# Sigmoids of the gates moved ahead of two copies, and products of zeros around two attentions

**Trace summary.** One profiled execution on the slowest core, in us unless ns is written; L12 is line 12 of the kernel. 1 busy time (PEld: TensorE's weight loads), 2 busy tenths in 40 slices (PEclk: granted clock), 3 DMA queues, 4 the chain that ended last, 5 costly groups with the idle time before them and its releaser, 6 DMA issues. The chain is left out here.

```text
span 3782.8 us, 48048 instructions
## 1 busy us (share of the span) xinstructions
PE 3675.5 (97%) x20650; PEld 2723.7 (72%) x20650; DVE 714.1 (19%) x1588; ACT 521.1 (14%) x1277; POOL 168.6 (4%) x155
## 2 busy tenths in 40 slices
PE   8999999999999999999999989999999999999999
PEld 6756677776567676765775767568888888888886
DVE  1012300101410136331002462320110101101001
ACT  1012300101300133231102322210000000000000
POOL 0000000000000003010011130010000000000000
PEclk9998999999899999899999998999999999999999
DMA  6422143333234331134334112458778777777773
GB/s 275 167 108 78 67 163 137 141 159 135 78 139 167 127 114 56 47 139 175 134 145 164 45 56 79 176 200 298 272 278 296 272 286 288 275 298 274 286 288 145
DMA packets 57356, 664.53 MB, mean 176 GB/s; under 512 B 7904, under 2 KB 8544, under 8 KB 11520
## 3 DMA queue, kind: packets, MB, share of 16 engines
q1 hardware_dynamic: 52704, 651.25, 45.3%
q10 hardware_dynamic: 4512, 11.24, 0.8%
HBM read 661.42 MB, written 1.05 MB: 175 GB/s over the span
## 5 line engine op out<-in xcount | busy, mean ns | idle before, releaser
L3571 PEld LDWEIGHTS psum<-arena,ring 128*128 128x128 f32 x7168 | 834.7, 191 | 104.0 <-issue 102.4
L3571 PE MATMUL psum<-arena,ring 128*128 128x128 f32 x7168 | 836.4, 274 | 1.4 <-DVE arena L3697 1.4
L613 PE MATMUL psum<-xT_norm,ring 128*128 128x256 f32 x3520 | 773.4, 381 | 0.0
L613 PEld LDWEIGHTS psum<-xT_norm,ring 128*128 128x128 f32 x3520 | 672.1, 191 | 113.4 <-issue 23.9
L3579 PE MATMUL psum<-ring,arena 128*128 128x512 f32 x896 | 420.3, 593 | 0.0
L624 PE MATMUL psum<-ring,arena 128*128 128x512 f32 x880 | 386.6, 592 | 0.0
L624 PEld LDWEIGHTS psum<-ring,arena 128*128 128x128 f32 x880 | 167.2, 190 | 187.0 <-issue 184.2
L3692 DVE TENSOR_TENSOR arena<-arena,psum 128x128 f32<-128x128 f32 x224 | 64.9, 290 | 1083.1 <-ACT arena L3654 1083.1
L672 DVE TENSOR_TENSOR arena<-arena,psum 128x256 f32<-128x256 f32 x110 | 46.3, 421 | 1064.6 <-ACT arena L653 1064.6
L3579 PEld LDWEIGHTS psum<-ring,arena 128*128 128x128 f32 x896 | 153.6, 191 | 110.9 <-issue 110.9
L3654 ACT ACTIVATE arena<-psum 128x128 f32<-128x128 f32 x224 | 62.3, 278 | 1142.8 <-PE psum L3571 1142.8
(11 more groups left out here) (542 smaller groups left out, 2833.5 us busy)
## 6 DMA issues: line engine op xcount, KB each, us to landing
ring<-in_moe_w SPq DMA_DIRECT2D x224, 1536.0 KB, 6.2
ring<-in_ffn_w SPq DMA_DIRECT2D x50, 3072.0 KB, 10.1
ring<-in_merge_w SPq DMA_DIRECT2D x16, 2048.0 KB, 8.4
ring<-in_feat_w SPq DMA_DIRECT2D x12, 2048.0 KB, 8.1
ring<-in_ffn_w SPq DMA_DIRECT2D x15, 1024.0 KB, 9.8
ring<-in_ev_in_w SPq DMA_DIRECT2D x4, 2048.0 KB, 7.8
ring<-in_od_in_w SPq DMA_DIRECT2D x4, 2048.0 KB, 8.3
ring<-in_merge_w SPq DMA_DIRECT2D x8, 1024.0 KB, 11.7
```

Of the source, the lines that this page charges most:

```text
L613: last = pe.matmul(prog.psum[:, t, m * S:(m + 1) * S], wm[:, k, t * P:(t + 1) * P], prog.xT[:, k, :], start=(k == 0), stop=(k == KT - 1))
L3571: last = pe.matmul(psum[:, s % 2, x * P:(x + 1) * P], m[:, x, i, :], xg[:, i, :], start=(i == 0), stop=(i == KT - 1))
```

**Old kernel.**

- time, median of 3: 3791.98 us (3787.92 to 3794.32)
- the profiled execution's own time: 3784.64 us
- its span: 3782.8 us
- mean granted TensorE clock: 0.975
- TensorE matmul busy: 3675.5 us (97%)
- TensorE weight load busy: 2723.7 us (72%)
- VectorE busy: 714.1 us (19%)
- ScalarE busy: 521.1 us (14%)
- GpSimd busy: 168.6 us (4%)
- products of zeros in the two attentions (L825): 68
- even layer's attention, TensorE: 350.73 to 415.08 us
- odd layer's attention, TensorE: 994.42 to 1034.04 us

**Reference program.**

```python
z = rmsnorm(x, mix_norm) @ ev_w_in                 # queries, keys, values, gate logits
gates = sigmoid(gate_logits)                       # 12 heads x 3 branches
o = g[..., 0:1] * o_c + g[..., 1:2] * o_s + g[..., 2:3] * o_w
x = x + concat(gmlp, o) @ ev_w_out
```

```python
s = masked_softmax(q @ k.T * scale, mask); o = s @ v
x = x + concat(o_c, o_d) @ od_w_out
```

**Change tried.** A helper `stay_busy` issues n products of zeros, of the same form as those of `keep_busy`, into a bank that is free. It is called with 6 at the end of every `attention` (there are two), with 5 behind the last turn of the even mixer's first phase, and with 4 behind the last turn of the odd mixer's first phase. `keep_busy` now also runs in step `total`, ahead of the turn of the last group. In the even mixer ScalarE touches the sigmoid once on a constant (`prog.warm`) and takes the gates' sigmoids ahead of the copies `fill(8)` and `fill(10)`, no longer behind them.

```diff
+def stay_busy(prog, pe, bank, n):
+
+    zeros = prog.const("zero").bitcast(BF16)[:, 0:P]
+    for _ in range(n):
+        pe.matmul(prog.psum[:, bank, :], zeros, spread(zeros.unsqueeze(1), 4, P), start=True, stop=True)
+
@@ attention, tensor
             for i in range(total + 2):
                 if i < total:
                     score(i, groups[i])
-                if 1 <= i < total:
+                if 1 <= i <= total:
                     keep_busy(i)
                 if 1 <= i <= total:
                     turn(i - 1, groups[i - 1])
                 if i >= 2:
                     values(i - 2, groups[i - 2])
+            stay_busy(prog, pe, 0, 6)
@@ even_mixer, tensor
                 f = 6 + p
                 pe.wait_ge(turned_by[f % 2], (f - 4) // 2 + 1)
                 turn(4 + (p - 1), (lambda b: raw_pair(b, p), lambda b: rot_pair(b, p)))
+            stay_busy(prog, pe, 2, 5)
@@ even_mixer, scalar
             fill(6)
             act.wait_ge(bank_full, 9)
             act.activation(z[:, 0, VS:VS + 420], proj(4, 0), ACT.Copy).then_inc(z_scalar, 1)
-            fill(8)
-            fill(10)
+            act.activation(prog.warm, prog.ident[:, 0:1], ACT.Sigmoid)
             act.wait_ge(z_scalar, 6)
             act.wait_ge(z_vector, 4)
             act.activation(gates, z[:, :, GL:GL + 36], ACT.Sigmoid).then_inc(gate_ready, 1)
+            fill(8)
+            fill(10)
@@ odd_mixer, tensor
                     turn(4 + (f - 2) % 4, [lambda b, p=p: z[:, b, at + p * P:at + (p + 1) * P] for p in (2 * j, 2 * j + 1)])
+            pe.wait_ge(z_ready, 8)
+            stay_busy(prog, pe, 2, 4)
```

**Predicted.** Around both attentions of the first block, TensorE or a short ScalarE and VectorE chain sets the pace. Terms of 1.9, 0.7, 3.2, 3.4, 2.4 less 0.5 give 11.1 us, taken as 9: 3783 us, range 3777 to 3791.

**Effect.** The edit hardly moved the run time (-0.4%).

With the change the kernel took 3774.24 us in the median (3761.4 to 3788.75) against 3789.95 us (3773.46 to 3797.16) for the kernel before: 15.7 us less, a ratio of 0.996 with a 95% interval of 0.9951 to 0.997, or 11 to 19 us. The profiled executions took 3784.64 us before and 3774.67 us after, 10.0 us apart. The one of after lies within 0.5 us of its median; the one of before was 5.3 us quicker than its own.

What follows compares the result with a forecast made beforehand.

Steps and rivals of the forecast that it cites:

- The gates: Ahead of the first attention: with the sigmoid earlier, gate products end near 348.2 us, not 350.11 us; 1.9 us off.
- Values, transposes and projection at full clock: Ends of the attentions: 3.2 us on the second's values, 1.7 us twice on transposes, about 1.2 us on each projection.
- The six products behind the values: Behind both attentions: they fit the first gap of 1.74 us but overrun the second, about 0.9 us, by 0.5 us.
- The products ahead of the attentions: Five ahead of the first attention save 0.7 us in its first groups; four ahead of the second bring nothing.
- the sum of 11.1 us: All terms together if the clock holds everywhere: 1.9 + 0.7 + 3.2 + 3.4 + 2.4 - 0.5 us.
- one of the falls to remain: Sparse products of 64 columns stay in between, so one clock fall remains: 9 us off in place of 11.1 us.

**Why the forecast had the right direction but too small a gain.**

I forecast 9 us less, 3783 us with a range from 3777 us. The measured gain was 15.7 us (11 to 19), and 3774.24 us lies below the range. Of the 8.8 us between forecast and time, 6.7 us are gain that I had not priced and 2.0 us the starting point: the three executions of before that I had gave a median of 3791.98 us, and 20 gave 3789.95 us.

**The main cause of the gain** is the four products of zeros ahead of the last turn of each attention. TensorE had waited there 1.7 us for ScalarE, for the exponentials and the copy behind them, and then came the turn and 32 narrow value products of 64 columns. In the second attention the granted clock fell from 2.4 to 1.2 GHz in the turn or in these values in all four traces without the fillers (6.75 to 6.93 us in place of 3.68 us) and in none of the four with them. In the first attention it fell there in one of the four without (6.93 us) and in none of the four with them, so for that one the traces alone would not decide. These products alone made the kernel 0.9975 of before (0.9963 to 0.9986; 3786.01 us against 3793.9 us). With all of the change but them, nothing was gained: 1.001 (0.9994 to 1.0025). The place accounts for the gain of these products alone: from the last turn to the norm behind the projection the second attention took 37.91 us, against 43.99 and 43.85 us in the traces with none of the fillers, and the first took 40.41 us against 41.72 and 44.40 us. That is 7 to 10 us, and the medians are 7.9 us apart. The page "TensorE: Matmul & The Clock Gate" of the Trainium skill says, in What's actually happening, that the throttled clock is the default and that activity releases it. The traces agree: matmul work that computes nothing kept the clock at 1.00.

**The gates.** The step: with the sigmoid ahead of two copies, the gate products end 1.9 us earlier, all of it on the path. Right. With the gates alone the time from the last turns to the first scores went from 5.28 us to 3.24 us, and the kernel took 3791.61 us against 3793.9 us (0.9984 to 1.0002): a size that fits, but not clear of noise. The table load now runs at 340.95 us while TensorE still projects, and the two copies behind the sigmoid ran with no table load of their own:

```profile
340.95 1.28 ACT L1220 ACT_TABLE_LOAD   x1
342.24 0.20 ACT L1220 ACTIVATE norm_stats<-constants 128x1 f32<-128x1 f32 x1
346.74 0.26 ACT L1223 ACTIVATE arena<-arena 128x72 f32<-128x72 f32 x1 [4.30 <-DVE arena L1297]
346.92 0.60 ACT L1189 ACTIVATE arena<-psum 128x512 f32<-128x512 f32 x1
347.80 0.60 ACT L1189 ACTIVATE arena<-psum 128x512 f32<-128x512 f32 x1 [0.28 <-PE psum L1115]
```

This agrees with the page "ScalarE: Activation LUTs" of the Trainium skill, which says in Table sets: the hidden batching unit that copy is a member of every table set.

**Values, transposes and projection at full clock.** The step: 3.2 us on the second attention's values, 1.7 us on each set of 16 transposes, 1.2 us on each projection. Right in the profiled pair: 6.93 to 3.68 us; 3.65 to 1.94 us twice; 28.94 and 28.79 to 27.63 us.

**The six products behind the values.** The step: they fit the first gap and overrun the second by 0.5 us. They fit the first, where GpSimd works on for 1.3 us behind the values; the overrun in the second was 0.8 us. On their own they gave nothing (0.9998, 0.9988 to 1.0009). In the second attention the clock is down before they come, and they then took 2.77 us in a gap of 0.9 us. At the first, the one trace shows 38.74 us against 41.72 us, and why the median has nothing of it is open. With the last turn covered they hold the clock behind the first attention: 38.74 us from the last turn to the next norm, against 40.41 us where the last turn's products stood alone.

**The products ahead of the attentions.** The step: five of them save 0.7 us in the first groups of the first attention, four bring nothing in the second. In the first attention the two traces that have the products differ. In the trace of the change the first groups fell to half clock all the same, and the stretch from the last turns to the attention's last turn took 62.62 us against 62.24 us with the gates alone. In the trace of the change without the last turn's products they ran at full clock and the stretch took 61.08 us; none of the six traces without the five products kept it there. In its window from 350 us the granted clock is 1.00, where the trace of the change has 0.74:

```profile
350.00:354.00 4.00, 3.06 (x34) 2.04 (x32) 0.89 (x5) 3.72 (x26) 0.00 (x0) 1.00 0.95 403
```

So they hold the clock there in some executions, for about 1 us, and how often is not shown. In the second attention the four products left the idle stretch of 3.44 us behind the first scores as it was. From its turns to its last turn the two traces that have them took 36.06 and 36.39 us, the six that do not 34.65 to 35.68 us: where I expected nothing they cost 0.4 to 1.7 us. What the two places together do to the median is open: without both the kernel took 3777.68 us against 3784.41 us (0.9964 to 1.0001).

**The steps that failed.** There are two, both about the size of the gain at the ends of the attentions.

First, I took 2 us off the sum of 11.1 us because I expected one of the falls to remain, as the value products stay sparse. In the traced execution the fall in the first groups did remain, but I had that in the sum with only 0.7 us. At the ends, where the large terms were, none did: all three traces with products in both places kept 2.4 GHz from the last turn to the projection (38.7 us each end). Only where the six behind the values were missing did the clock fall behind the first attention.

Second, I priced the falls by one execution, and even the whole sum of 11.1 us is 4.6 us short of what was measured. In its trace the first attention's end fell late and lost 3.0 us (41.72 against 38.74 us). With the gates alone, whose code there is that of before, it fell ahead of and in the values and lost 5.7 us (44.40 us). The profiled execution of before, 3784.64 us, was also 5.3 us quicker than the median of 3789.95 us. Against it the profiled execution of after gained 10.0 us, which is near the sum; against the median it gained 15.7 us. In that pair the first attention with the gates ahead of it gave 2.4 us, the two ends 3.0 and 5.3 us, and the second attention lost 0.7 us: 10.0 us. Falls in stages that the change does not touch moved both ways: 2.9 us gained in the feed-forwards, 2.1 us lost behind the second attention. The one place for which a trace shows a larger loss than I had priced is the first attention's end, by 2.7 us, in one of four traces without the fillers. The other three were of executions 5.3, 9.1 and 24.3 us quicker than the median of their kernel, so how often it falls so early is not shown. Where the rest lies is open: before was traced once, and the code behind the second projection, the same in all kernels, took 2703.0 to 2728.4 us in the eight traces.

**What to carry to other kernels.**

Put filler products where the clock falls first, ahead of sparse work: once it is down they run at half speed and outlast the gap that they were to fill. Look up the clock at a place in more than one trace before you price it, for executions of one kernel do not all have the same falls. A filler behind the last product of a phase is free only if another engine keeps the phase open longer than it lasts: six products of 1.46 us fit where GpSimd had work left, and cost 0.8 us where it had none.

**What the runs showed of the hardware that I had not expected.**

- The clock fell behind waits of 1.1 to 1.7 us in front of narrow products, but not each time: 128x64 float32 products ran at 0.61 and 0.50 granted clock behind a wait of 1.71 us, and behind a wait of the same length in the first attention they kept 1.00 in three traces of four. In one trace the clock was down behind a wait of 1.09 us, and in two others it held behind the same wait.
- TensorE counted as busy for 4.00 us of a window of 4 us at a granted clock of 0.50, in the values of the second attention (1028 to 1032 us before, 1020 to 1024 us without the last turn's products). A high busy share says nothing about the clock.
- The spread of this kernel goes with the clock. In 20 executions of the change a span of 3759.6 us had a mean granted clock of 0.983 and one of 3786.9 us had 0.975.
